# Reordering the first and last expert steps of a two-layer decoder's mixture of experts

### Which function is being tuned?

```python
def _moe_ffn(x, router_w, router_bias, w_in, w_out):
    s = jax.nn.sigmoid(t.astype(F32) @ router_w.astype(F32))
    ...
    _, e_sel = lax.top_k(jnp.where(e_mask, sb, -jnp.inf), TOPK_EXPERTS)
    gw = jnp.take_along_axis(s, e_sel, axis=1)
    gw = gw / jnp.sum(gw, axis=-1, keepdims=True)
    ...
    h = jnp.einsum('ncd,ndf->ncf', xb, w_in[chunk_exp])
    h = jax.nn.silu(h[..., :EXPERT_FF]) * h[..., EXPERT_FF:]
    yb = jnp.einsum('ncf,nfd->ncd', h, w_out[chunk_exp]).reshape(-1, d)
    ...
for i in range(DEPTH):
    ...
    f = _moe_ffn(x, router_w, router_bias, p['moe_w_in'], p['moe_w_out'])
    x = _layer_norm(DEEPNORM_ALPHA * x + f, p['ln_g'][1], p['ln_b'][1])
```

### What was edited?

The order of work at both ends of the expert phase is altered. The tables of experts 8 to 15 are compared and summed within expert 1's first product and read out together (`table_slots(layer, 2, 2)`), ahead of expert 0's second product. Expert 1's rows are transposed after the second piece of expert 0. `slots_and_gates` is cut into four parts, of which three stand between later steps. The scaling of the residual rows by ALPHA is dropped: the gates are divided by ALPHA and the norm's epsilon by its square. At the end, the second piece of expert 15's first product runs ahead of expert 14's second product, and the loads follow that order.

```diff
@@ second_done
-        return E * STEP * layer + E * STEP - (0 if e == E - 1 else CB + CA - 1)
+        return E * STEP * layer + E * STEP - (0 if e == E - 1 else CB + CA - 2)
@@ loads
-                order = [(moe_in, E - 1, 0)] + [(moe_out, E - 2, c) for c in range(CB)]
-                order += [(moe_in, E - 1, c) for c in range(1, CA)] + [(moe_out, E - 1, c) for c in range(CB)]
+                order = [(moe_in, E - 1, c) for c in range(2)] + [(moe_out, E - 2, c) for c in range(CB)]
+                order += [(moe_in, E - 1, c) for c in range(2, CA)] + [(moe_out, E - 1, c) for c in range(CB)]
@@ ScalarE, moe
-                for q in range(3, 6):
-                    high(q)
+                high(3)
+                high(4)
+                rows_high(1, 1)
+                high(5)
                 silu(0, 0)
                 high(6)
-                rows_high(1, 1)
                 step(0, 0)
...
                 s = E - 2
+                high(CA + 3, s)
                 hidden_high(0, s)
-                high(CA + 3, s)
                 high(CA + 4, s)
+                high(CA + 5, s)
                 out_rows(0, s)
-                high(CA + 5, s)
                 high(CA + 6, s)
+                high(CA + 7, s)
                 silu(1, E - 1)
-                high(CA + 7, s)
@@ VectorE, tables
+            def table_match(layer, group):
...
+            def table_slots(layer, group, n=1):
+                done = group + TABLES * layer
+                dve.wait_ge(tab_mm, done + n)
...
+                dve.wait_ge(tok_v, done + n)
+                v_.tensor_copy(slot_tok[0:CAP, 0, e0:e0 + n * PER_TABLE], tok_f[0:CAP, e0:e0 + n * PER_TABLE]).then_inc(slot_tok_v, n)
@@ VectorE, gates
-                    step(v_.tensor_tensor(gate[:, k, :], gate[:, k, :], gsum[:, :], ALU.mult))
+                    step(v_.scalar_tensor_tensor(out=gate[:, k, :], in0=gate[:, k, :], scalar=1.0 / ALPHA, in1=gsum[:, :],
+                                                 op0=ALU.mult, op1=ALU.mult))
@@ VectorE, moe
                 low(0)
                 rows_low(0, 0)
-                low(1)
-                table(layer, 2)
-                low(2)
-                table(layer, 3)
-                for q in range(3, 6):
+                for q in range(1, 5):
                     low(q)
+                rows_low(1, 1)
+                low(5)
                 activate(0, 0)
                 low(6)
-                rows_low(1, 1)
-                step(0, 0)
-                slots_and_gates(layer)
+                table_match(layer, 2)
+                low(7)
+                hidden_low(0, 0)
+                table_match(layer, 3)
+                low(8)
+                low(9)
+                activate(1, 1)
+                low(10)
+                table_slots(layer, 2, 2)
+                rows_low(0, 2)
+                low(11)
+                low(12)
+                gates(layer)
                 dve.wait_ge(rows_out, 16 * TT * (layer + 1))
-                for t in range(TT):
-                    own.mark(v_.tensor_scalar(xrow[:, t, :], xrow[:, t, :], ALPHA, None, ALU.mult))
-                own.wait()
                 step(1, 1)
-                with dve.Fori(0, (E - 4) // 2) as i:
-                    step(0, 2 * i + 2)
-                    step(1, 2 * i + 3)
+                slots(layer)
+                step(0, 2)
+                near_slots(layer)
+                step(1, 3)
+                last_slots_gates(layer)
+                with dve.Fori(0, (E - 6) // 2) as i:
+                    step(0, 2 * i + 4)
+                    step(1, 2 * i + 5)
                 s = E - 2
+                low(CA + 3, s)
                 hidden_low(0, s)
-                for q in range(CA + 3, CA + 7):
+                for q in range(CA + 4, CA + 8):
                     low(q, s)
                 activate(1, E - 1)
-                low(CA + 7, s)
@@ VectorE, combine
-                    norm_variance(layer * 6 + 2 + t, t)
+                    norm_variance(layer * 6 + 2 + t, t, LN_EPS / ALPHA ** 2)
@@ TensorE, moe
-                def step(par, s):
+                def step(par, s, tables=False):
                     for c in range(CA):
                         first_product(1 - par, s + 1, CA + c, s)
                         if c == 0:
                             h_transpose(par, s)
+                        if tables and c == 2:
+                            for group in range(2, TABLES):
+                                table(layer, group)
                     if not isinstance(s, int) or s < E - 2:
                         rows_transpose(par, s + 2)
+                    if tables:
+                        pe.wait_ge(slot_tok_v, TABLES * (layer + 1))
                     second_product(par, s, 2 * CA, s)
...
                 for c in range(CA):
                     first_product(0, 0, c)
-                    if c < TABLES - 2:
-                        table(layer, c + 2)
-                rows_transpose(1, 1)
-                step(0, 0)
+                    if c == 1:
+                        rows_transpose(1, 1)
+                step(0, 0, True)
...
                 s = E - 2
+                first_product(1, E - 1, CA, s, 0)
                 h_transpose(0, s)
-                first_product(1, E - 1, CA, s, 0)
-                second_product(0, s, CA + 1, s)
-                for c in range(1, CA):
+                first_product(1, E - 1, CA + 1, s, 1)
+                second_product(0, s, CA + 2, s)
+                for c in range(2, CA):
                     first_product(1, E - 1, CA + CB + c, s, c)
```

More of the change, by code:

```diff
@@ L1099, in norm_scaled, with norm_variance @@
                 own.n = own.n + 1
-            def norm_variance(s, t):
+            def norm_variance(s, t, eps=LN_EPS):
                 dve.wait_ge(var_a, s + 1)
-                v_.tensor_scalar(mv[:, t, 1:2], mv[:, t, 1:2], 1.0 / D, LN_EPS, ALU.mult, ALU.add).then_inc(ln_var, 1)
+                v_.tensor_scalar(mv[:, t, 1:2], mv[:, t, 1:2], 1.0 / D, eps, ALU.mult, ALU.add).then_inc(ln_var, 1)
             def norm_last(i, t):
@@ L1205, in match_tokens @@
                                         experts.unsqueeze(3).to_broadcast([P, TT, PER_TABLE, CAP]), ALU.is_equal)
-            def table(layer, group):
+            def table_match(layer, group):
                 done = group + TABLES * layer
@@ L1212, in table, with step, gates @@
                 match_tokens(match[:, group % 2], place, group).then_inc(match_v, 1)
-                dve.wait_ge(tab_mm, done + 1)
+            def table_slots(layer, group, n=1):
+                done = group + TABLES * layer
+                dve.wait_ge(tab_mm, done + n)
                 e0 = group * PER_TABLE
[L1215 to L1222, removed]
-                    own.wait()
+                v_.tensor_reduce(tok_f[0:CAP, e0:e0 + n * PER_TABLE], ps[0:CAP, 5, 128 + 2 * e0:128 + 2 * e0 + 2 * n * PER_TABLE]
+                                 .rearrange("p (e a) -> p e a", a=2), AX_X, ALU.add).then_inc(tok_v, n)
+                dve.wait_ge(tok_v, done + n)
+                v_.tensor_copy(slot_tok[0:CAP, 0, e0:e0 + n * PER_TABLE], tok_f[0:CAP, e0:e0 + n * PER_TABLE]).then_inc(slot_tok_v, n)
+            def table(layer, group):
+                table_match(layer, group)
+                table_slots(layer, group)
+            def step(ins):
+                own.mark(ins)
+                own.wait()
+            def gates(layer):
                 for k, oh in enumerate((oh1, oh2)):
@@ L1230, in slots_and_gates, with slots @@
                 for k in range(2):
-                    step(v_.tensor_tensor(gate[:, k, :], gate[:, k, :], gsum[:, :], ALU.mult))
+                    step(v_.scalar_tensor_tensor(out=gate[:, k, :], in0=gate[:, k, :], scalar=1.0 / ALPHA, in1=gsum[:, :],
+                                                 op0=ALU.mult, op1=ALU.mult))
+            def slots(layer):
                 dve.wait_ge(placed_v, 1 + layer)
@@ L1240, in slots_and_gates, with near_slots @@
                 v_.tensor_copy(most[:, :], most_f[:, :]).then_inc(slots_v, 1)
+            def near_slots(layer):
+                pos = placed[:, 0:TT * E].rearrange("p (t e) -> p t e", e=E)
                 step(v_.tensor_scalar(scb[:, :, :], pos, float(CAP), float(2 * E * S), ALU.is_ge, ALU.mult))
@@ L1251, in slots_and_gates, with last_slots_gates @@
                 step(v_.tensor_tensor(near_gate[:, :, :], near_gate[:, :, :], gate[:, :, :], ALU.mult))
+            def last_slots_gates(layer):
                 for k, oh in enumerate((oh1, oh2)):
```

### Where does the old version spend its time?

One profiled execution on the slowest core, in us unless ns is written; L12 is line 12 of the kernel. 1 busy time (PEld: TensorE's weight loads), 2 busy tenths in 40 slices (PEclk: granted clock), 3 DMA queues, 4 the chain that ended last, 5 costly groups with the idle time before them and its releaser, 6 DMA issues.

```text
span 1418.6 us, 16649 instructions
## 1 busy us (share of the span) xinstructions
PE 1288.5 (91%) x5915; PEld 1005.6 (71%) x5915; DVE 993.6 (70%) x1050; ACT 784.9 (55%) x974; POOL 114.8 (8%) x153
## 2 busy tenths in 40 slices
PE   7999998797877999999789999999887799999986
PEld 6788885475565888888567778756655588888863
DVE  2345444565668888888674797877656888888866
ACT  3134343343355777777456575737243577787762
POOL 0001011101100000000310000000020000000022
PEclk9999998899988999999899999999988899999997
DMA  8421110102767999999951111000076799999964
GB/s 277 141 81 65 64 61 0 59 1 65 277 242 278 388 410 398 407 400 398 334 168 60 60 60 60 30 30 0 0 263 241 269 372 412 401 406 403 393 237 156
DMA packets 99218, 296.76 MB, mean 209 GB/s; under 512 B 6964, under 2 KB 33588, under 8 KB 99158
## 3 DMA queue, kind: packets, MB, share of 16 engines
q1 hardware_dynamic: 87638, 254.01, 47.7%
q0 software_dynamic: 6912, 25.17, 4.7%
q10 hardware_dynamic: 4608, 16.78, 3.0%
HBM read 272.87 MB, written 23.07 MB: 209 GB/s over the span
## 4 chain that ended last, share of the span: by engine, by line
PE 75%; DVE 13%; ACT 7%; issue 3%; DMA 1%; ACTq 1%; DVEq 0%; SPq 0%; POOL 0%; POOLq 0%
PE ps L1606 21%; PE ps L1608 20%; PE ps L1607 20%; DVE wl L1279 3%; ACT wh L774 3%; PE ps L1804 2%; PE ps L1662 2%; ACT arena L762 1%; DVE wl L1119 1%; PE ps L1751 1%; PE ps L1685 1%; PE ps L1674 1%; DVE xl L1279 1%; DVE arena L1204 1%; PE ps L1649 1%
## 5 line engine op out<-in xcount | busy, mean ns | idle before, releaser
L1279 DVE TENSOR_TENSOR xl<-ring,xh 128x2048 fp32r<-128x2048 f32 x128 | 292.6, 2286 | 40.0 <-ACT xh L774 39.9
L774 ACT CAST xh<-ring 128x2048 fp32r<-128x2048 f32 x128 | 244.0, 1908 | 56.6 <-PE ps L1608 55.1
L1279 DVE TENSOR_TENSOR wl<-ring,wh 128x2048 fp32r<-128x2048 f32 x64 | 146.7, 2292 | 62.0 <-ACT wh L774 60.5
L1606 PE MATMUL ps<-xh,xgTh 128*128 128x512 f32 x376 | 154.8, 412 | 28.9 <-DVE xl L1279 18.6
L774 ACT CAST wh<-ring 128x2048 fp32r<-128x2048 f32 x64 | 122.2, 1909 | 57.5 <-PE ps L1608 40.3
L1607 PE MATMUL ps<-xh,xgTl 128*128 128x512 f32 x376 | 150.8, 401 | 0.0
L1608 PE MATMUL ps<-xl,xgTh 128*128 128x512 f32 x376 | 150.7, 401 | 0.0
L1606 PE MATMUL ps<-xh,wh 128*128 128x512 f32 x288 | 114.0, 396 | 1.1 <-DVE xl L937 0.9
L1607 PE MATMUL ps<-xh,wl 128*128 128x512 f32 x288 | 112.3, 390 | 0.0
L1608 PE MATMUL ps<-xl,wh 128*128 128x512 f32 x288 | 112.2, 389 | 0.0
L1606 PE MATMUL ps<-wh,xh 128*128 128x256 f32 (+1 forms) x256 | 88.4, 345 | 21.1 <-DVE wl L1119 15.8
(11 more groups left out here) (270 smaller groups left out, 2699.1 us busy)
## 6 DMA issues: line engine op xcount, KB each, us to landing
ring<-in_l_moe_w_in SPq DMA_DIRECT2D x128, 1024.0 KB, 7.5
ring<-in_l_moe_w_out SPq DMA_DIRECT2D x64, 1024.0 KB, 7.4
ring<-in_l_w_in SPq DMA_DIRECT2D x22, 1024.0 KB, 5.2
near<-arena ACTq DMA_DIRECT2D x32, 512.0 KB, 6.6
ring<-in_l_w_o SPq DMA_DIRECT2D x10, 1024.0 KB, 4.8
ring<-in_l_mem_wkv SPq DMA_DIRECT2D x4, 1024.0 KB, 9.9
rows<-xrow SPq DMA_DIRECT2D x8, 512.0 KB, 9.4
xrow<-in_x SPq DMA_DIRECT2D x4, 512.0 KB, 5.0
```

Source lines behind the costliest of these rows:

```text
L774: a.copy(wq_h[q % 3], ring[:, slot_of(n), :]).then_inc(wq_a, 1)
L1279: v_.tensor_tensor(wq_l[q % 3], ring[:, slot_of(n), :], wq_h[q % 3].bitcast(F32), ALU.subtract).then_inc(chunks_used, 1)
L1606: t_.matmul(dst, hi, moving_hi, start=first, stop=False)
```

### How long did it take before?

| what | before |
|---|---|
| time, median of 3 | 1424.11 us |
| profiled execution: its time, its span | 1420.31 us, 1418.6 us |
| busy: TensorE, VectorE, ScalarE, GpSimd | 1288.5, 993.6, 784.9, 114.8 us |
| share of the chain that ended last: TensorE, VectorE, ScalarE | 75%, 13%, 7% |
| first expert product starts, layer 0 and layer 1 | 383.29 us, 1065.73 us |
| last expert's rows copied out, layer 1 | 1393.51 us |

### What happened to the run time?

Faster: a run takes 1.4% less time than it did.

The kernel takes 1404.09 us (median of 4 runs, 1400.02 to 1411.15) against 1424.47 us before (1423.45 to 1425.54): a ratio of 0.9862, with a 95% interval of 0.9821 to 0.9903. That is 20 us, where 35 were forecast; the time lies above the range of 1380 to 1402.

A forecast was written before the change was run, and what follows sets the result against it. TensorE was taken to bound both expert phases, with time to win only at their ends. Two layers of 14 us in front plus 3.5 at the back gave 35 us, so about 1389 us, 8 times in 10 within 1380 to 1402.

The forecast's parts named there:

- the front of each expert phase: Start of each expert phase, where TensorE waits for VectorE: net gain of about 14 to 15 us per layer.
- spreads the block over three steps, each of which has some 2 us of VectorE slack: Front: gates and slots spread, residual scaling dropped; the 9.30 us wait for a weight piece goes.
- The new waits at the tables: Front: TensorE waits for the second comparison, 3 us, and the joint table read before expert 0's second product, 4.4 us.
- the term for the half clock: Front: about 5 us of half-clock matmuls that follow the removed waits go as well.
- The back: End of each expert phase: reordering the work of experts 14 and 15 gains 3 to 4 us per layer.
- covers the 3.35 us wait: Back: expert 15's second piece before expert 14's second product covers TensorE's 3.35 us wait; waits around expert 15's transpose remain.
- The place named for the gain: Front: the weight piece that VectorE began at 442.66 us should start near 428.
- The rival: Middle: loads at 405 GB/s can't run ahead, won time is lost, 4.4 us table wait stays: about 1428 us; slower given 0.04.

### Why the kernel got faster, and by 20 us instead of 35

**What made it faster.** The main cause is the front of each expert phase, as forecast: TensorE waits there for VectorE 11.6 us a layer instead of 17.8. Before, it waited four times: 1.3 and 2.0 us around the token tables, 5.15 us for expert 1's low halves, and 9.30 us for one weight piece behind a long block of gates, slots and residual scaling. After the change it waits 2.98 and 4.29 us at the tables, and 4.3 us in four waits for weight pieces. With fewer matmuls at half clock (19 instead of 26 at the front of layer 0), the phases had gained 7.0 and 7.9 us by expert 6's first product. Two parts of this were tried alone. With the gates and slots in one block again, but without the scaling, the kernel takes 1413.58 us against 1405.90: spreading them is worth 7.7 us, and the two phases agree (323.2 and 323.5 us against 319.6 and 318.2). In that kernel the wait for the block is 6.75 us where it had been 9.30 before the change, with the scaling. With the old order at the back alone it takes 1410.88 us: 5 us, in spreads that overlap. What the earlier row transpose and the moved tables are worth each was not run alone.

**The step that failed: "spreads the block over three steps, each of which has some 2 us of VectorE slack".** The prediction took VectorE's idle time to serve wherever in a step the parts of the block (gates, slots, near slots, last gates) stood, and priced them at nothing. The idle time exists, but in another place. VectorE idles 1.8 to 2.06 us ahead of the last weight piece of a step, waiting for ScalarE's half; the parts were put behind that piece, where the next piece is due at once. So 7.5 us of parts cost TensorE 4.3 us of waiting in each layer. Moved one piece ahead, the same parts cost 0.6 us, and the kernel took 1400.35 us instead of 1405.90, with phases of 316.3 and 316.2 us instead of 319.6 and 318.2. The Trainium skill, "PSUM — Partial Sum Buffer", section "Engine vs sequencer instructions", says that VectorE's queue is strictly first in, first out; the trace agrees, since the piece behind the near slots began only at 477.70 us, when they had ended, though VectorE had idled 2.06 us just before.

**The new waits at the tables**, for the second comparison and for the joint read of the tables, were forecast at 3 and 4.4 us and measured 2.98 and 4.29. That mechanism and its size were right. The second step that failed is the term for the half clock. The sum took away "about 5 us" of half-clock matmuls as if no new wait would bring any: behind the two new waits, 19 matmuls of 512 columns in layer 0 (16 in layer 1) again ran in 0.63 us instead of 0.39, one about every 0.43 us instead of 0.23: 3.8 us lost, against 26 matmuls and 5.2 us before. The term was worth 1.4 us, not 5. With the read of the tables alone moved two weight pieces earlier, the 4.29 us wait and the slow stretch behind it both went, and the kernel took 1395.37 us.

**The sum put right.** Forecast per layer at the front: 17.8 + 5 - 7.4 = 15.4, written as 14 to 15. Less 4.3 for the parts and 3.8 for the half clock, it is 7.3 us; measured 7.0 and 7.9.

**The back** was forecast at 3 to 4 us a layer. With the old order put back alone, the time gave 2.5 us a layer and the length of that stage in the profiles 1.6, both within the spread of executions. The step that failed there was that running expert 15's second piece before expert 14's second product "covers the 3.35 us wait": it became a wait of 2.75 us, and the wait of expert 15's transpose grew from 1.4 to 3.2 us, since the low half of the last weight piece now stands ahead of the activation that it waits for. The wait that shrank most is another, that for expert 15's hidden low half, from 2.90 to 0.96 us, and slow matmuls still follow it.

**The place named for the gain** missed with the same steps: the weight piece that began at 442.66 us before was forecast near 428 and began at 438.17, in an execution that entered the phase 5.07 us later. Counted from the phase's start it began 9.6 us earlier than before, where 14.7 were forecast.

**The rival**, that the loads near 405 GB/s give everything back, did not come true. With the parts one piece ahead and the tables read early in one kernel, it took 1389.18 us, at 389 to 410 GB/s in the middle, and TensorE's waits for weight pieces at the front of layer 0 are 0.6 us in all. So the place of two groups of small VectorE instructions was worth 16.7 us of the 1405.90. That the time equals the forecast of 1389 us is a coincidence. This kernel also lacks the wait for the joint read, which the forecast had left in at 4.4 us: by expert 6's first product it has gained 18.7 and 18.9 us on the kernel before, where 14 to 15 were forecast, and the back and the code around the phases gave less.

### What carries over to other kernels?

Idle time on an in-order engine belongs to a place in its program, not to a step as a whole: find the instruction behind which it stands, and put the extra work ahead of that instruction. When a wait is taken away, count the half-clock stretch behind it as gained only if no new wait of like length takes its place. A read that frees a shared accumulator bank should stand right behind the work that fills it, since two instructions of 0.17 us, queued behind two weight pieces and an activation, held TensorE for 4.29 us.

### What did the runs show of the hardware?

Whether a wait was followed by half clock (1.2 GHz of the two levels) was not settled by its length alone. In layer 0 of the change's first profile, matmuls began at full speed behind the wait of 2.98 us and slowed about 1.5 us after its end:

```profile
412.84 0.48 PE L1633 MATMUL ps<-xh,xgTh 128*128 128x512 f32 x1
413.15 0.40 PE L1634 MATMUL ps<-xh,xgTl 128*128 128x512 f32 x1
...
413.90 0.63 PE L1634 MATMUL ps<-xh,xgTl 128*128 128x512 f32 x1
```

When the same program ran again, the first matmul of 512 columns behind the same wait of 2.98 us was already slow (0.76 us). Behind the wait of 4.29 us they were slow from the first in the first profile (0.80, then 0.63 us), and from 0.6 us after its end when it ran again. Behind the waits of 0.69 to 1.77 us for weight pieces at the front they were not slow at all. With the tables read early, a wait of 1.78 us at the same place in layer 0 was followed by 7 slow matmuls, though, from 1.1 us after its end. At the back, a wait of 2.75 us in layer 0 was followed by none, and one of 2.79 us in layer 1 of the same execution by 13 slow matmuls. The Trainium skill, "TensorE: Matmul & The Clock Gate", section "Part 1: The HAM clock gate", says that the default state is throttled and that activity releases the throttle; the trace agrees in so far as each slow stretch at the front of the change stands behind a wait of TensorE.

The same program spread wider than before: eight executions of the change took 1400.02 to 1416.63 us, all those of the kernel before 1420.31 to 1428.81. Two profiles of the change differ by 5 us between the expert phases, in code whose order the diff leaves alone. With the tables read early the spread was 1393.77 to 1396.50 us. Over the eight executions of the change the time goes with the mean granted clock: 0.969 to 0.972 in the five up to 1404.80 us, then 0.968, 0.965 and 0.958 at 1407.00, 1411.15 and 1416.63 us. That the clock's grants make the spread is likely from this, but no run shows what sets them.
